# Experts with 64 fixed rows each in 16 tiles, and a router on the normalised rows

## The diff under test

Each expert gets 64 fixed slots, two experts to a tile: 8 fixed tiles, and as before 16 overflow blocks in 8 tiles. A list `ORDER` gives the order in which tiles are worked: overflow tiles 15, 14 and 13 stand between fixed ones. The sets of weights go round in that order, all five for overflow experts too. The router's products take the rows as normalised, before gain and bias; gain goes into the router's weights, and bias through a product with ones into its bias. `keep_warm` puts products with unused results behind the router's. The number of overflow blocks is found by a shift and not by seven comparisons.

```diff
-CAP = 96
-QUAD = 32
+CAP = 64
 SPILL = 64
 MORE = 16
 FIXED = NE * CAP // P
 TILES = FIXED + MORE * SPILL // P
 LOST = 4096
 WSETS = 4
-FIXED_SET, SPILL_SET = (2, 3, 0, 1, 4), (3, 0, 1, 2)
+ROUND = (2, 3, 0, 1, 4)
+ORDER = (0, 1, 2, 3, 4, 15, 5, 6, 14, 7, 8, 13, 9, 10, 11, 12)
+USES = tuple(2 * t + q for t in ORDER for q in range(2))
 WSET = 3 * SLOT
 
 
-def experts_of(t):
-
-    return [(4 * t + c) * QUAD // CAP for c in range(4)]
-
-
 def set_of(g):
 
-    return FIXED_SET[g % 5] if g < NE else SPILL_SET[(g - NE) % WSETS]
+    return ROUND[USES.index(g) % len(ROUND)]
+
+
+def place(g):
+
+    return USES.index(g) // 2
 
 
 def earlier(g):
 
-    if g < NE:
-        return g - 5
-    if g >= NE + WSETS:
-        return g - WSETS
-    return max(e for e in range(NE) if set_of(e) == set_of(g))
-
-
-def last_tile(g):
-
-    if g < NE:
-        return max(t for t in range(FIXED) if g in experts_of(t))
-    return FIXED + (g - NE) * SPILL // P
+    return USES[USES.index(g) - len(ROUND)]
+
+
+def loads_of(g):
+
+    return sum(set_of(e) == set_of(g) and (e < NE) == (g < NE) for e in USES[0:USES.index(g) + 1])
...
-        if t >= FIXED:
-            return [(slice(SPILL * q, SPILL * q + SPILL), NE + 2 * (t - FIXED) + q) for q in range(2)]
-        e = experts_of(t)
-        if e[0] == e[1] and e[2] == e[3]:
-            return [(slice(0, 2 * QUAD), e[0]), (slice(2 * QUAD, P), e[2])]
-        return [(slice(QUAD * c, QUAD * c + QUAD), e[c]) for c in range(4)]
+        return [(slice(CAP * q, CAP * q + CAP), 2 * t + q) for q in range(2)]
...
-            for e in range(5, NE):
-                sp.wait_ge(*due(k, k.m_gu, last_tile(earlier(e)) + 1))
-                gate_up(e)
-                sp.wait_ge(*due(k, k.m_dn, last_tile(earlier(e)) + 1))
-                down(e)
+            for e in USES[len(ROUND):]:
+                if e < NE:
+                    sp.wait_ge(*due(k, k.m_gu, place(earlier(e)) + 1))
+                    gate_up(e)
+                    sp.wait_ge(*due(k, k.m_dn, place(earlier(e)) + 1))
+                    down(e)
...
-                at = bass.IndirectOffsetOnAxis(ap=k.ids[:, t, 0:1], axis=0)
+                at = bass.IndirectOffsetOnAxis(ap=k.ids[:, ORDER[t], 0:1], axis=0)
...
-                pe.wait_ge(*due(k, n1.x, i + 1))
+                pe.wait_ge(*due(k, n1.z, i + 1))
                 if i >= 1:
                     pe.wait_ge(*due(k, n1.c, i))
                 for f in range(KD):
-                    t = m.transpose(ps[:, 4 + f // 4, (f % 4) * P:(f % 4) * P + r], k.x1[0:r, i, f * P:(f + 1) * P], k.ident[0:r, 0:r])
+                    t = m.transpose(ps[:, 4 + f // 4, (f % 4) * P:(f % 4) * P + r], k.xg[0:r, i % 2, f * P:(f + 1) * P], k.ident[0:r, 0:r])
...
+                if i == 0:
+                    pe.wait_ge(*due(k, k.m_gr, 1))
+                    m.matmul(ps[:, 7, 0:NG + NE], k.ones[:], k.brow[:], start=True, stop=True).then_inc(k.m_br, 1)
...
+            def keep_warm(n):
+                for _ in range(n):
+                    m.matmul(ps[:, 3, :], k.ident[:], k.sel[:], start=True, stop=True)
+
+            keep_warm(4)
...
             m.matmul(ps[:, 7, 5 * NE:6 * NE], k.ones[:], seen[:, 5 * NE:6 * NE], start=True, stop=True).then_inc(k.m_pos, 1)
 
+            keep_warm(4)
             for n in range(2):
                 pe.wait_ge(*due(k, k.m_slot, n + 1))
                 for i, (c, r) in enumerate(TOKENS):
                     t = m.matmul(ps[:, 6, 128:128 + 3 * M], k.here[0:r, n, i, :], k.sent[0:r, n, i].rearrange("p c t -> p (c t)"),
                                  start=(n == 0 and i == 0), stop=(n == 1 and i == 4))
             t.then_inc(k.m_back, 1)
+            keep_warm(3)
...
-                    pe.wait_ge(*due(k, (k.w_gu, k.w_dn)[w][set_of(g)], (32, 16)[w] * (g // 5 + 1)))
+                    pe.wait_ge(*due(k, (k.w_gu, k.w_dn)[w][set_of(g)], (32, 16)[w] * loads_of(g)))
                 else:
-                    pe.wait_ge(*due(k, k.o_in[set_of(g)][w], (32, 16)[w] * ((g - NE) // WSETS + 1)))
+                    pe.wait_ge(*due(k, k.o_in[set_of(g)][w], (32, 16)[w] * loads_of(g)))
...
+                r = TOKENS[i][1]
+                if i == 4:
+                    act.wait_ge(*due(k, k.m_wo, 5))
+                    for q in range(4):
+                        t = s.copy(k.out[0:r, 1, 256 * q:256 * q + 256], ps[r * q:r * q + r, 0, 0:256])
+                    t.then_inc(k.m_tail, 1)
                 if i >= 2:
                     keep(i - 2)
                 if i == 4:
-                    act.wait_ge(*due(k, k.m_wo, 5))
-                    r = TOKENS[i][1]
-                    for q in range(4):
-                        t = s.copy(k.xg[0:r, 0, 256 * q:256 * q + 256], ps[r * q:r * q + r, 0, 0:256])
-                    t.then_inc(k.m_tail, 1)
-                norm_root(act, nc, k, n1, i, TOKENS[i][1])
-                norm_apply(act, nc, k, n1, i, TOKENS[i][1])
-            keep(3)
+                    keep(3)
+                norm_root(act, nc, k, n1, i, r)
+                if i >= 2:
+                    act.wait_ge(*due(k, n1.t, i - 1))
+                    act.wait_ge(*due(k, n1.x, i - 1))
+                norm_apply(act, nc, k, n1, i, r, k.xg[0:r, i % 2, :])
...
+            T20 = [P, KD, NG + NE]
+            step(v.tensor_tensor(k.rb[:], k.router[:], k.prm[:, 3 * KD:4 * KD, None].broadcast_to(T20), ALU.mult))
+            v.tensor_reduce(k.brow[:], k.rb.rearrange("p f c -> p c f"), AX.X, ALU.add).then_inc(k.m_gr, 1)
+            step(v.tensor_tensor(k.router[:], k.router[:], k.prm[:, 2 * KD:3 * KD, None].broadcast_to(T20), ALU.mult))
+            dve.wait_ge(*due(k, k.m_br, 1))
+            step(v.tensor_tensor(k.rbias[:], k.rbias[:], ps[:, 7, 0:NG + NE], ALU.add))
...
+                step(v.tensor_tensor(x, k.xg[0:r, i % 2, :], k.lnp[0:r, 0, :], ALU.mult))
...
-            step(v.tensor_scalar(k.off[:], count, float(CAP), None, ALU.is_gt))
-            for n in range(1, 7):
-                out = a[:, 8:8 + NE] if n == 6 else k.off[:]
-                step(v.scalar_tensor_tensor(out, count, float(CAP + n * SPILL), k.off[:], ALU.is_gt, ALU.add))
+            step(v.tensor_scalar(k.over[:], count, float(SPILL - 1 - CAP), 0.0, ALU.add, ALU.max))
+            step(v.tensor_tensor(k.over[:], k.over[:], k.bits[:, 2:3].broadcast_to([P, NE]), ALU.logical_shift_right))
+            step(v.tensor_copy(a[:, 8:8 + NE], k.over[:]))
```

More of the change, by code:

```diff
@@ L204, in _ @@
             pool.memset(k.run[:], 0.0).then_inc(k.s_set, 1)
+            pool.memset(k.bits[:, 2:3], 6).then_inc(k.s_set, 1)
             for t, pattern, base, step in ((k.first_e[:], [[CAP, NE]], 0, 0), (k.iota_u[:], [[1, MORE]], 0, 0),
@@ L210, in _ @@
                 pool.iota(t, pattern, base=base, channel_multiplier=step, allow_small_or_imprecise_dtypes=True).then_inc(k.s_set, 1)
-            pool.wait_ge(*due(k, k.s_set, 22))
+            pool.wait_ge(*due(k, k.s_set, 23))
         @block.tensor
@@ L340, in _ @@
                     (k.prm[:, 42:43], "kv_norm_g", "a (c p) -> p (a c)"), (k.prm[:, 0:KD], "ln2_g", "a (c p) -> p (a c)"),
-                    (k.prm[:, KD:2 * KD], "ln2_b", "a (c p) -> p (a c)"))):
+                    (k.prm[:, KD:2 * KD], "ln2_b", "a (c p) -> p (a c)"),
+                    (k.prm[:, 2 * KD:3 * KD], "ln1_g", "a (c p) -> p (a c)"), (k.prm[:, 3 * KD:4 * KD], "ln1_b", "a (c p) -> p (a c)"))):
                 act.dma_start(dst, d[name][one].rearrange(pat, p=P)).then_inc(k.s_prm, 16)
@@ L371, in _ @@
                     if c == 0:
-                        act.wait_ge(*due(k, k.s_prm, 16 * 13))
+                        act.wait_ge(*due(k, k.s_prm, 16 * 15))
                         act.wait_ge(*due(k, k.a_zero, 5))
@@ L502, in _ @@
             ch.settle()
-            dve.wait_ge(*due(k, k.s_prm, 16 * 13))
+            dve.wait_ge(*due(k, k.s_prm, 16 * 15))
             def windows(src_p, src_s, c, tap):
@@ L1434, in norm_root, with norm_apply @@
     nc.scalar.activation(k.rn[0:r, i, 0:1], k.mv[0:r, i, 1:2], ACT.Sqrt, bias=k.eps[0:r, 0:1]).then_inc(s.sd, 1)
-def norm_apply(act, nc, k, s, i, r):
+def norm_apply(act, nc, k, s, i, r, out=None):
     x = k.x1[0:r, i, :]
     act.wait_ge(*due(k, s.rs, i + 1))
-    nc.scalar.activation(x, x, ACT.Identity, scale=k.rn[0:r, i, 0:1], bias=k.rn[0:r, i, 1:2]).then_inc(s.z, 1)
+    nc.scalar.activation(x if out is None else out, x, ACT.Identity, scale=k.rn[0:r, i, 0:1], bias=k.rn[0:r, i, 1:2]).then_inc(s.z, 1)
 def experts(k, l, n1, n2):
@@ L1508, in _ @@
             down(4)
-            for e in range(5, NE):
-                sp.wait_ge(*due(k, k.m_gu, last_tile(earlier(e)) + 1))
-                gate_up(e)
-                sp.wait_ge(*due(k, k.m_dn, last_tile(earlier(e)) + 1))
-                down(e)
+            for e in USES[len(ROUND):]:
[4 more added lines that the diff above has]
+                    down(e)
             if last:
-                sp.wait_ge(*due(k, k.m_dn, last_tile(14) + 1))
```

(36 more changed lines are left out.)

## The computation

```python
def decoder_layer(x, pos, past_ckv, past_krope, h_pool, h_conv, h_sconv, mix_params, moe_params, ln_params):
    ln1_g, ln1_b, ln2_g, ln2_b = ln_params
    mix, st = token_mixer(x, pos, past_ckv, past_krope, h_pool, h_conv, h_sconv, *mix_params)
    x = layer_norm(ALPHA * x + mix, ln1_g, ln1_b)
    x = layer_norm(ALPHA * x + hier_moe(x, *moe_params), ln2_g, ln2_b)
    return x, st

def hier_moe(x, router_g, router_g_b, router_e, router_e_b, w_gate, w_up, w_down):
    gl = (x @ router_g).astype(jnp.float32) + router_g_b.astype(jnp.float32)
    pg = jax.nn.softmax(gl, axis=-1)
    g_idx = jnp.argmax(gl, axis=-1)             # one of 4 groups
    ...
    top_w, top_i = lax.top_k(jax.nn.softmax(el_sel, axis=-1), TOP_K)   # 2 of its 4 experts
    ...
    h = jax.nn.silu(jnp.einsum('btd,edf->btef', x, w_gate)) * jnp.einsum('btd,edf->btef', x, w_up)
    h = h * comb.astype(x.dtype)[..., None]     # D_MODEL 1024, d_ff 256, 16 experts
    return jnp.einsum('btef,efd->btd', h, w_down)
```

## The kernel as it stood

| | |
|---|---|
| time, median of 3 (lowest to highest) | 2058.93 us (2053.37 to 2061.65) |
| profiled execution: its time, its span | 2058.04 us, 2056.3 us |
| mean granted TensorE clock | 0.933 of full |
| TensorE matmul busy | 1833.0 us, 89% |
| VectorE, ScalarE, GpSimd busy | 814.0, 461.7, 391.5 us |
| L1699, gate and up | 1,568 instructions, 285.4 us |
| L1721, down | 896 instructions, 145.1 us |
| bytes moved by DMA | 280.36 MB, of them 79.12 MB on the software queue |

### Its profile

One profiled execution on the slowest core, in us unless ns is written; L12 is line 12 of the kernel. 1 busy time (PEld: TensorE's weight loads), 2 busy tenths in 40 slices (PEclk: granted clock), 3 DMA queues, 4 the chain that ended last, 5 costly groups with the idle time before them and its releaser, 6 DMA issues. The chain is left out here.

```text
span 2056.3 us, 26508 instructions
## 1 busy us (share of the span) xinstructions
PE 1833.0 (89%) x10554; PEld 1219.5 (59%) x10554; DVE 814.0 (40%) x1627; ACT 461.7 (22%) x979; POOL 391.5 (19%) x413
## 2 busy tenths in 40 slices
PE   4999889999999959999569988989999998799990
PEld 3877666788886433333258766668888855333330
DVE  1586455433332431111426764563433335211116
ACT  0115434111111121111221353431111112111111
POOL 0004135000000001246100130520000041112555
PEclk7998999999999969999779989999999998799995
DMA  9104135322234347960470130552222264299103
GB/s 293 18 1 120 44 96 188 113 75 70 71 106 156 157 183 308 415 280 4 159 162 1 54 99 11 160 165 91 87 78 70 99 266 187 103 375 407 49 1 130
DMA packets 166882, 280.36 MB, mean 136 GB/s; under 512 B 66123, under 2 KB 128169, under 8 KB 152873
## 3 DMA queue, kind: packets, MB, share of 16 engines
q1 hardware_dynamic: 101144, 195.47, 26.8%
q0 software_dynamic: 39504, 79.12, 11.5%
q10 hardware_dynamic: 26112, 4.07, 1.4%
HBM read 359.92 MB, written 33.68 MB: 191 GB/s over the span
## 5 line engine op out<-in xcount | busy, mean ns | idle before, releaser
L1699 PE MATMUL ps<-space,xT 128*32 128x512 f32 (+1 forms) x1568 | 285.4, 601 | 0.0
L1226 PE MATMUL ps<-space 128*128 128x272 f32 x1024 | 250.4, 393 | 0.0
L429 PE MATMUL ps<-xT,space 128*128 128x272 f32 (+1 forms) x960 | 223.8, 397 | 0.0
L1226 PEld LDWEIGHTS ps<-space 128*128 128x128 f32 x1024 | 195.0, 190 | 39.6
L429 PEld LDWEIGHTS ps<-xT,space 128*128 128x128 f32 (+1 forms) x960 | 183.4, 191 | 39.9
L1699 PEld LDWEIGHTS ps<-space,xT 128*32 128x32 f32 (+1 forms) x1568 | 83.5, 123 | 144.7 <-issue 141.1
L1234 PE MATMUL ps<-space 128*128 128x272 f32 x640 | 157.1, 393 | 0.0
L1947 DVE SCALAR_TENSOR_TENSOR space<-space,ps 128x256 f32<-128x256 f32 x40 | 27.1, 677 | 325.6 <-ACT space L1793 325.6
L1721 PE MATMUL ps<-space 128*32 128x512 f32 (+1 forms) x896 | 145.1, 595 | 1.5 <-DVE space L1953 1.5
L1234 PEld LDWEIGHTS ps<-space 128*128 128x128 f32 x640 | 121.9, 190 | 24.8
L1226 PE MATMUL ps<-xT,space 128*128 128x272 f32 x512 | 127.8, 393 | 0.0
(11 more groups left out here) (364 smaller groups left out, 2482.3 us busy)
## 6 DMA issues: line engine op xcount, KB each, us to landing
space<-in_w_in SPq DMA_DIRECT2D x44, 1024.0 KB, 5.4
space<-in_exp_w_down SPq DMA_DIRECT2D x32, 1024.0 KB, 13.3
space<-in_exp_w_gate SPq DMA_DIRECT2D x26, 1024.0 KB, 11.5
space<-in_exp_w_up SPq DMA_DIRECT2D x26, 1024.0 KB, 14.3
space<-in_w_o SPq DMA_DIRECT2D x8, 1024.0 KB, 5.9
space<-y_rows SPq DMA_DIRECT2D x16, 512.0 KB, 6.7
fifth<-in_exp_w_gate SPq DMA_DIRECT2D x6, 1024.0 KB, 18.2
fifth<-in_exp_w_up SPq DMA_DIRECT2D x6, 1024.0 KB, 23.5
```

The costliest lines, as they stand in the source:

```text
L429: t = nc.tensor.matmul(ps[0:m, 2 * (n % 4) + h, 0:HN], w[:, f, c * P:c * P + m], k.xT[:, f, h, :], start=(f == 0), stop=(f == KD - 1))
L1226: t = m.matmul(out, w[:, f, :], x[:, f, :], start=(first and f == 0), stop=(f == H - 1), skip_group_check=True)
L1699: i = m.matmul(ps[r, 6 + t % 2, :], k.xgT[:, t % 2, f, r], gate_up_of(g)[:, f], start=(f == 0), stop=(f == KD - 1), skip_group_check=True)
```

## Forecast, written ahead of the run

The prediction took TensorE to bound the expert stage: 2059 - 94 (fewer tiles) + 56 (waits for loads) - 12 (routing) = 2009 us; with some waits partly hidden, 2004 us was likeliest, range 1970 to 2034 us.

## Measured

Change in run time: -2.9%.

| | before | changed |
|---|---|---|
| time, median of 4 (lowest to highest) | 2060.29 us (2053.37 to 2064.92) | 2001.16 us (1990.41 to 2009.65) |
| ratio to before, 95% interval | | 0.9713 (0.9654 to 0.9771) |
| profiled execution: its time, its span | 2058.04 us, 2056.3 us | 2009.65 us, 2007.9 us |
| mean granted TensorE clock | 0.933 | 0.928 |
| bytes moved by DMA, on the software queue | 280.36 MB, 79.12 MB | 317.95 MB, 116.84 MB |

The change saves 59 us by the medians. The software queue, which loads the overflow experts, moves 37.7 MB more, which is about 12 more experts of 3.15 MB.

The account below looks back on a forecast made before the run.

Parts of the forecast that it names:

- Eight tiles at 11.70 us: Expert stage: 16 tiles for 20 in each of two layers, 8 x 11.70 = 94 us less on TensorE's path.
- about 5 a layer: Expert stage: about 5 waits a layer for weights, an estimated 5.6 us each, 28 us a layer, 56 us in both.
- way to the slower side: Sync queue blocks each second expert's load until a down product: eight tiles a layer wait 7 us, 2065 us; slower, chance 0.03.
- its own list: Waits counted: third and fourth fixed tile, one tile after each empty one, one or two overflow tiles at the end.
- The byte limit itself: Expert stage: a tile of two fresh experts needs 7.2 MB, at 415 GB/s 17.3 us against 11.7.
- Overflow tiles at the end: one or two waits: End of each layer's expert stage: one or two overflow tiles wait for loads, within the about 5 a layer.
- The routing: 12 us: Ahead of the expert stage: products in the routing's waits and a shorter last router turn save 6 us a layer, 12 in all.
- The prediction's premise: Ahead of the stage TensorE leaves waits slow: 20 small products take 5.08 us, the first gate-and-up 8.74 against 7.02 later.
- The chance of 0.91 for faster: Whole kernel: faster by over 0.5% has chance 0.91, within 0.5% 0.06, slower 0.03.
- 106 us of savings: Both layers: the savings forecast, 94 us from fewer tiles and 12 us from the routing, before waits are charged.

## Review

### Why the prediction was right in the sum and wrong in a step

The forecast was 2004 us (1970 to 2034) for a kernel with 16 tiles of two experts in place of 20, and a router that starts earlier. Measured were 2001.16 us for 2060.29, a ratio of 0.9713 (0.9654 to 0.9771).

**The main cause.** The kernel is faster because TensorE, busy without a gap in the expert stage before, has four tiles fewer to work in each of two layers, at 11.7 us each: 94 us. A second saving of 14 us lies ahead of the stage, and one of 2 us in the first two tiles' gate-and-up. About 59 us of this were given back in the stage by late weight loads: 44.6 us of waiting, and 14.7 us by which the gate-and-up behind the waits took longer than its usual 7.09 us. Elsewhere 2 us came on top. To the rounding that is the 48.4 us between the two traces; the medians differ by 59 us.

**Eight tiles at 11.70 us.** Right. The pieces of a tile that doesn't wait are 7.02 + 3.43 + 0.37 + 0.88 us in both traces. A tile worked in halves of 64 slots costs what one in quarters of 32 did: 7.09 and 7.07 us of gate and up in the trace of the kernel before.

**The waits: "about 5 a layer" of 5.6 us, 56 us, because a tile of two fresh experts needs 7.2 MB against 415 GB/s.** This is the step that failed: the size came out and the cause didn't. There were four waits a layer, near 8, 3, 8 and 3.5 us. While TensorE still worked on the tiles before the first of them in the second layer, the DMA engines moved 23 GB/s for 5 us; they were full only afterwards, at 418 GB/s, when TensorE stood. In that slack a load that the fourth tile needed, with a free place, was held in the sync queue for 13 us. The queue issues in program order, and gate and up of the second expert stood behind a wait for a down product. With the same loads issued in the order in which their places come free, the kernel took 1943.9 us (ratio 0.9421, 0.9388 to 0.9455), 57 us less, and the waits fell from 44.6 to 5.1 us. So in this order of tiles the give-back was made by the queue's order and not by the bytes alone. That edit does two things, it takes away the blocking wait and it puts gate and up ahead of down weights; their shares were not separated. The prediction had the blocking only as its way to the slower side, with eight waits of 7 us a layer, and left it out of the likeliest case.

That the size agreed is luck. The sum had ten waits of 5.6 us and nothing for the clock; measured were eight waits, 5.6 us each in the mean, and 14.7 us of slow products behind them. The count of five a layer does not follow from its own list either: two fixed tiles, one tile after each of three empty ones and one or two at the end make six or seven.

**The byte limit itself.** It exists, but the strewn order of tiles, with two empty tiles between fixed ones, kept the kernel clear of most of it. With the loads issued as their places come free but the tiles in order of number, so that the empty ones come last, the time was 2010.7 us, 67 us more than with the empty tiles strewn, and the DMA engines stood full at 421 GB/s for 83 us with TensorE busy 65 of them. The Trainium skill, "DMA: Bandwidth & Descriptors", section "Specifications", gives a fabric ceiling of 435 GB/s; the trace agrees, at 421 GB/s with a DMA share of 1.01. The prediction charged the limit of a run of loading tiles to a stage with gaps in it. Over the whole expert stage of the second layer the DMA engines averaged 329 GB/s in the changed kernel and 371 GB/s with the loads issued as their places come free. Full engines alone are no wait: the kernel before had them full at 415 GB/s over 25 us and never waited for gate and up.

**Overflow tiles at the end: one or two waits.** Wrong. All eight waits stood before fixed tiles, the last before the tenth tile worked in each layer. The overflow loads come from the GpSimd queue, which by its program issues gate and up of both experts before it waits for the down product; that this is why they were on time was not tested. Overflow tiles can wait: with the tiles in order of number and the loads issued as their places come free, 7.7 us of waiting stood ahead of them.

**The routing: 12 us.** Right in the sum: 7.5 and 6.4 us shorter in the two layers. With the routing part undone alone the kernel took 2022.8 us, 22 us more by the medians, and the stretch was 6.6 and 6.9 us longer. How this splits between the fill products (those with unused results, in the routing's waits) and the earlier router is open: without the fill products alone the kernel took 2010.9 us, but its runs (1998 to 2013 us) and those of the changed kernel (1990 to 2010 us) overlap, and the traces show the whole stretch unchanged. The prediction's premise held: the 20 small products fell from 5.08 to 3.94 us and the first gate-and-up of the second layer from 8.74 to 7.04 us.

**The chance of 0.91 for faster** stood on 106 us of savings against 56 us of waits. Even with the tiles in order of number and the loads issued as in the changed kernel, 2037.8 us, the kernel was 1.3% faster than before.

### To carry to other kernels

When the work per load shrinks, look at the queue that issues the loads before counting bytes: a wait in it holds back every later load, also those whose place is free, and the sign is a low DMA share while the compute engine still works, here 18 to 30 us before it stood and the DMA engines were full. Sort the issues by the time at which their places come free; here that was worth 57 us, about as much as the whole change. The bandwidth is the next limit, and here steps that load nothing, placed between those that load, were worth 67 us against the same steps at the end. The Trainium skill, in "DMA: Bandwidth & Descriptors", section "Rules for kernel authors", advises to issue a DMA early and wait on its semaphore late; here a load with a free place stood 13 us in the queue because another load's wait came before it.

### What the runs showed of the hardware

The same router products ran at two speeds. Up to the last of them the kernel without fill products has the same instructions as the changed one, and yet 32 of them took 3.65 us in its trace and 5.28 us in the changed kernel's. The granted clock was 0.90 in a window over the first (1691 to 1696 us) and 0.66 over the second (1709 to 1712 us). What made the difference was not found. Behind the router, with fill products, it was 0.65 (1716 to 1722 us), 0.79 (to 1738) and 1.00 up to the first gate-and-up; without them TensorE stood for 6.3 us, and from 1697 us to the first gate-and-up, at 1726 us, it was 0.50. Eight transposes ahead of the first gate-and-up took 1.16 us with the fill products and 1.98 us without. Of the clock's two levels 0.50 is 1.2 GHz and 1.00 is 2.4 GHz.

The length of a wait alone did not tell how slow the products behind it were. In the second layer of the changed kernel the gate-and-up took 9.70 us behind a wait of 8.1 us, 7.09 behind 2.5, 8.68 behind 8.0 and 9.66 behind 3.7.
